# Making the weighted one-hot of the second key with one fp32 instruction per token

## The chip, the cores and the metric

The kernel runs on one core of a Trainium2 chip. The metric is the device time of one execution in microseconds (us); the median of three runs is given. The engines are named as in the profile: PE is the matrix engine (PEld its weight loads), DVE the vector engine, ACT the scalar engine, POOL the gpsimd engine, SP the engine that only issues DMAs.

## The reference

One step of a decoder layer: attention and convolution for 512 prompt tokens and 32 sample tokens (T = 544), then the PEER block on all of them. The change is in PEER:

```python
s1 = jnp.einsum('chk,nk->chn', q[..., :HALF_Q], k1)      # 128 first keys
s2 = jnp.einsum('chk,nk->chn', q[..., HALF_Q:], k2)      # 128 second keys
v1, i1 = lax.top_k(s1, PEER_TOPK)
v2, i2 = lax.top_k(s2, PEER_TOPK)
...
eid = e1 * N_KEYS + e2                                   # 8 heads x 16 experts per token
gate = jax.nn.softmax(sc, axis=-1)
act = jax.nn.gelu(jnp.einsum('chkd,cd->chk', exp_u[eid], xc))
out = jnp.einsum('chk,chkd->cd', gate * act, exp_v[eid])
```

## The kernel before

For 400 of the tokens (DT = 400) the kernel doesn't gather experts. It multiplies all 16384 experts with all of these tokens and weighs the result with a table of gates: for each token a 128 x 128 matrix that holds at (first key, second key) the gate of that expert, and zero nearly everywhere. The "gates' stage" makes this table. A token has 128 slots (8 heads x 16), and they lie on the 128 partitions: `e1T`, `e2T` and `wT` hold for each slot (row) and token (column) the first key, the second key and the gate. The table of one token is the product of two one-hot matrices, 128 slots x 128 keys each: `hot` (1 where the key is the slot's first key) and `placed` (the slot's gate where the key is its second key). PE multiplies them with one fp32 matmul a token (L1519), which the profile shows as two records.

DVE and ACT make these matrices in batches of TB = 8 tokens, BATCHES = 50, in the loop `for n in range(BATCHES)` of the vector engine's program:

- DVE makes `hot_b` (L2067), the bf16 one-hot of the first keys of 8 tokens: `count`, a bf16 row 0..127 (each number twice), compared with `e1b`, the bf16 copy of the first keys. ACT widens it to fp32 `hot` (L1648).
- DVE makes `here` (L2070), the same for the second keys with `e2b`.
- DVE makes `placed` (L2074), fp32: `here` times the gate of its slot and token.

`hot` and `placed` have HOTS = 3 buffers, so batch n's `placed` waits for the matmuls of batch n-3 (`g_done`). `hot_b` has 2 buffers (`hot_made`). `here` has one, and `placed` waits for `here_made` of its own batch.

PE's program takes 40 tokens (5 batches) as a block of 10. Four tokens share a bank of PSUM, which ACT copies to `staged` (L1669); a DMA takes each block to `gates_kept`, and another to `gate`. In blocks 1 to 8 PE also computes one slice of the dense activations (L1483, 24 matmuls of 400 columns, 12 after 20 tokens and 12 after 40), for which ACT rounds `u_high` and DVE makes `u_low` (L2051), once every 5 batches. Before batch HOTS = 3, DVE waits for the last activation that came before the stage (`a_done`, L1470) and makes `h_low` in 8 instructions. On DVE all of this is in program order:

```python
for n in range(BATCHES):
    if n == HOTS:
        dve.wait_ge(a_done, WHOLE)
        split_h()
    if n % (GB // TB) == 2 and n // (GB // TB) in range(1, IN_GATES + 2):
        split_u(WHOLE + n // (GB // TB) - 1, (n // (GB // TB) - 1) % 2)
```

After the stage come the 32 groups over the experts. They load `gate` and need the stored table: the loads of `vv` (expert_v) and POOL's gathers wait for `gates_stored`, DVE's first product `gel<-gel,gate` for `gates_copied`. POOL has nothing to do in the gates' stage.

Of the kernel before, what the change touches and what calls it, by code (L numbers as in the profile page):

```python
# [17 lines left out]
BF16 = mybir.dt.bfloat16  # L18
U32 = mybir.dt.uint32
ALU = mybir.AluOpType  # L20
# [3 lines left out]
P = 128  # L24
# [27 lines left out]
PH, TOPK, NK = 8, 16, 128  # L52
# [14 lines left out]
DT = T - P - GS  # L67
END = P + DT
# [4 lines left out]
TB = 8  # L73
BATCHES = DT // TB
HOTS = 3
# [128 lines left out]
def wait(eng, sem, value):  # L204

    if not (isinstance(value, int) and value <= 0):
        eng.wait_ge(sem, value)
# [26 lines left out]
def spread(ap, shape):  # L234
    return ap.to_broadcast(shape)
# [809 lines left out]
def route(nc, d, s):  # L1045


    with ExitStack() as ctx:
        base = Region(nc, -(-nc.sbuf_base // 32) * 32, GEL_AT)
        e1T, e2T, wT = (base(n, [P, T]) for n in ("e1T", "e2T", "wT"))  # L1050
# [4 lines left out]
        iota_f = base("iota_f", [P, NK])  # L1055
# [21 lines left out]
        sem = lambda n: ctx.enter_context(nc.semaphore(n))  # L1077
# [42 lines left out]
        making = Region(nc, v_at + 2 * NK * GB * 4, GEL_AT)  # L1120
# [1 line left out]
        h0s = yT[:, :, 0:P]  # L1122
        assert KEPT >= 2
        spare = [Region(nc, s.catT_at + 4 * (m * T + P), s.catT_at + 4 * (m + 1) * T) for m in range(2)]
        e1b, e2b = (spare[0](n, [P, DT], BF16) for n in ("e1b", "e2b"))
        count = spare[1]("count", [P, NK, 2], BF16)
        hot = making("hot", [P, HOTS, TB, NK])
        placed = making("placed", [P, HOTS, TB, NK])
        hot_b = making("hot_b", [P, 2, TB // 2, NK, 2], BF16)
        here = making("here", [P, TB // 2, NK, 2], BF16)  # L1130
        p_high = sb("p_high", [P, 2 * CG, DT], F32R)
        p_low = sb("p_low", [P, 2 * CG, DT], F32R)
        dots = sb("dots", [P, FETCHED])
# [40 lines left out]
        u_rounded, u_split = sem("u_rounded"), sem("u_split")  # L1174
        early_in = [sem(f"early_in{b}") for b in range(EARLY_BUFS)]
        gates_copied = [sem(f"gates_copied{b}") for b in range(2)]
        hot_made, here_made, placed_made = sem("hot_made"), sem("here_made"), sem("placed_made")
        keys_made = sem("keys_made")
        v_rounded, v_split = sem("v_rounded"), sem("v_split")
        p_rounded, p_split = sem("p_rounded"), sem("p_split")  # L1180
# [206 lines left out]
        def _(pe):  # L1387
# [138 lines left out]
            def weigh(part, gg, m):  # L1526

                g = GROUPS * part + gg
                of, at = m * P // VC, m * P % VC
                if at == 0:  # L1530
                    pe.wait_ge(v_split, VS * g + of + 1)
                if m == 0:
                    pe.wait_ge(p_split, CG * (g + 1))
                if m >= KEPT:
                    wait(pe, y_added, SUMMED * g + m - KEPT - 3)
                known = isinstance(part, int)
                opens = m >= KEPT or known and part == gg == 0
                closes = m >= KEPT or known and (part, gg) == (PARTS - 1, GROUPS - 1)
                out = (y_bank(gg, m) if m >= KEPT else kept_ps[m])[:, 0:DT]
                _, top, rest = piece(part, gg, of)  # L1540
                for c in range(CG):
                    high = p_high[:, CG * (gg % 2) + c]
                    low = p_low[:, CG * (gg % 2) + c]
                    for n, (x, y) in enumerate(((top, high), (top, low), (rest, high))):
                        ins = pe.matmul(out, x[:, c, at:at + P], y, start=(opens and c == 0 and n == 0),  # L1545
                                        stop=(closes and c == CG - 1 and n == 2))
                ins.then_inc(v_done, 1)
# [254 lines left out]
        def _(dve):  # L1802
# [48 lines left out]
            for n in range(2):  # L1851
                dve.wait_ge(h0s_spread, n + 1)
                k = slice(4 * n, 4 * n + 4)
# [124 lines left out]
            for lo, hi, r in parts:  # L1978
                for i in range(lo, hi):
                    ins = nc.vector.tensor_tensor(shift[0:r, i], tops[0:r, i], spread(tops[0:r, i, :, 0:1], [r, PH, TOPK]),  # L1980
                                                  ALU.subtract)
# [26 lines left out]
            for n, (lo, hi, r) in enumerate(parts):  # L2008
                dve.wait_ge(gate_step, 4 + n + 1)
                for i in range(lo, hi):  # L2010
                    inv = gsum[0:r, i].rearrange("p (h o) -> p h o", o=1)
                    ins = nc.vector.tensor_tensor(tops[0:r, i], tops[0:r, i], spread(inv, [r, PH, TOPK]), ALU.mult)
# [5 lines left out]
            take_slots(1, e2T)  # L2018
            dve.wait_ge(slot_taken, 2)
            nc.vector.tensor_copy(e1b[:], e1T[:, P:END]).then_inc(keys_made, 1)  # L2020
            nc.vector.tensor_copy(e2b[:], e2T[:, P:END]).then_inc(keys_made, 1)

            dve.wait_ge(slot_turned, 3)
            take_slots(2, wT)
            dve.wait_ge(slot_taken, 3)
            dve.wait_ge(keys_made, 3)

            dve.wait_ge(picks_spread, 1)
            dve.wait_ge(picks_step, 3)
# [12 lines left out]
            def for_batch(x, n):  # L2042

                x = x[:, n * TB:(n + 1) * TB].rearrange("p (g o t) -> p g o t", o=1, t=2)
                return spread(x, [P, TB // 2, NK, 2])

            counts = spread(count[:].rearrange("p (o k) t -> p o k t", o=1), [P, TB // 2, NK, 2])
# [5 lines left out]
            def split_h():  # L2053
                for k in range(KT):
                    low(h_low[:, k, P:END], h2T[:, k, P:END], h_high[:, k], h_rounded, k + 1).then_inc(h_split, 1)

            def split_u(q, par):
                low(u_low[:, par], u[:, par], u_high[:, par], u_rounded, q - WHOLE + 1).then_inc(u_split, 1)
# [7 lines that stand above are left out]
                wait(dve, hot_made, n - 1)  # L2066
                nc.vector.tensor_tensor(hot_b[:, n % 2], counts, for_batch(e1b, n), ALU.is_equal  # L2067
                                        ).then_inc(hot_ready, 1)
                wait(dve, placed_made, n)
                nc.vector.tensor_tensor(here[:], counts, for_batch(e2b, n), ALU.is_equal).then_inc(here_made, 1)  # L2070
                wait(dve, g_done, TB * (n - HOTS + 1))
                dve.wait_ge(here_made, n + 1)
                w = wT[:, P + n * TB:P + (n + 1) * TB].rearrange("p (g t o) -> p g t o", t=2, o=1)
                nc.vector.tensor_tensor(placed[:, n % HOTS].rearrange("p (g t) k -> p g t k", t=2),  # L2074
                                        here[:].rearrange("p g k t -> p g t k"),
                                        spread(w, [P, TB // 2, 2, NK]), ALU.mult).then_inc(placed_made, 1)

            def split_v(part, gg, m):
                x, high, rest = piece(part, gg, m)
# [148 lines left out]
def build(nc, d):  # L2228

    with ExitStack() as ctx:  # L2230
        def kept(stack, name, shape, dt=F32):
            return stack.enter_context(nc.sbuf_tensor(name, shape, dt))

        s = Names()
        s["ident"] = kept(ctx, "ident", [P, P])
        s["catT_at"] = -(-nc.sbuf_base // 32) * 32
        s["catT"] = s["yT"] = kept(ctx, "catT_then_yT", [P, KT, T])
        with ExitStack() as first:
            s["qT"] = kept(first, "qT", [P, PAIRS, T])
            s["kT_at"] = -(-nc.sbuf_base // 32) * 32  # L2240
            s["kT"] = kept(first, "kT", [P, PAIRS, T])
            s["v_at"] = -(-nc.sbuf_base // 32) * 32
            s["v"] = kept(first, "v", [P, TILES, AW])
            s["gp"] = kept(first, "gp", [P, 2, TAPS - 1 + SEQ])
            s["gs"] = kept(first, "gs", [P, 2, DEC_B, TAPS - 1 + DEC_T])
            s["y"] = s.catT[:, PAIRS:KT]
            s["cw"], s["cb"] = kept(first, "cw", [P, 2, TAPS]), kept(first, "cb", [P, 2])
            s["pmask_in"] = ctx.enter_context(nc.semaphore("pmask_in"))
            s["cleared"] = []
            project(nc, d, s)  # L2250

            s["wo"] = nc.alloc_sbuf_tensor_at("wo", [P, KT, D], F32, offset=s.wo_at)
            s["wo_in"] = ctx.enter_context(nc.semaphore("wo_in"))
            mix(nc, d, s)
        route(nc, d, s)
# [65 lines left out]
```

## Time and profile before

| what | value |
|---|---|
| time, median of 3 runs | 1778.33 us (1776.22 to 1783.37) |
| profiled execution, its span | 1778.6 us |
| PE busy | 1714.8 us (96%) |
| DVE busy | 1434.8 us (81%) |
| ACT busy | 630.4 us (35%) |
| POOL busy | 463.6 us (26%) |
| gates' stage, first `hot_b` to last L1519 matmul | 625.89 to 769.23 us of the span |

Times in the rows are us from the start of the span. A row of the timeline gives the start of an instruction or of a run of equal ones, their time in total, and at its end in brackets the time that the engine idled before it and who released it. Instructions of DVE overlap: one starts a little before the end that the trace gives for the one ahead, so the distance from start to start, not the duration, is what an instruction takes of the engine.

### The profile page before, as it was taken

The page shows a single profiled execution, that of the slowest core. Times are in us where ns is not written, and L with a number is a line of the kernel's source. Part 1 is how long each engine was busy: PE and PEld are TensorE (multiplying, and loading weights), DVE is VectorE, ACT ScalarE, POOL GpSimd, SP SyncE. Part 2 cuts the span into 40 slices and gives each one's busy share as a digit, 9 for nine tenths or more (in the row PEclk, how much of TensorE's full clock was granted, in tenths as well). Part 3 has the DMA queues.
Part 4 walks back from the last instruction along what each step waited for, and adds up shares of the span by engine and source line. Part 5 has one row for each costly group of instructions (what it writes and reads, how often), then busy time and mean ns, then how long its engine had stood idle before and what let it go on. Part 6 is the DMA issues. An engine that isn't in the chain of part 4 may idle for free.

```text
span 1778.6 us, 26294 instructions
## 1 busy us (share of the span) xinstructions
PE 1714.8 (96%) x9429; PEld 1521.3 (86%) x9429; DVE 1434.8 (81%) x3037; ACT 630.4 (35%) x1040; POOL 463.6 (26%) x510
## 2 busy tenths in 40 slices
PE   7999889999999999989999999999999999999997
PEld 5777664576776579989999999999999999999996
DVE  5888452269999999957888888888888888888997
ACT  5323451211111267853333333333333333323333
POOL 1000000002223300013444444444433333323440
PEclk9999999999999999999999999999999999999999
DMA  8313703032220338888889888989998898987893
GB/s 272 115 67 125 275 31 113 33 126 72 72 72 24 104 95 249 247 247 309 298 309 322 302 307 313 316 301 308 320 319 300 309 321 302 312 302 268 305 346 103
DMA packets 200213, 396.99 MB, mean 223 GB/s; under 512 B 14927, under 2 KB 132717, under 8 KB 198669
## 3 DMA queue, kind: packets, MB, share of 16 engines
q1 hardware_dynamic: 158613, 244.29, 41.0%
q0 software_dynamic: 41472, 151.01, 24.0%
q8 instruction: 77, 1.26, 0.3%
q14 instruction: 51, 0.42, 0.1%
HBM read 359.55 MB, written 34.29 MB: 221 GB/s over the span
## 4 chain that ended last, share of the span: by engine, by line
PE 70%; DVE 9%; DMA 3%; ACT 1%; issue 1%; DVEq 0%; SPq 0%; POOLq 0%; ACTq 0%
PE bank L1545 29%; PE bank L1483 21%; PE bank L1470 7%; PE bank L1423 6%; PE bank L1401 3%; DVE placed L2074 3%; DMA vv<-in_v 2%; PE bank L1459 1%; DVE u_low L2051 1%; PE bank L1519 1%; DVE here L2070 1%; DVE hot_b L2067 1%; DMA rows<-in_u_rows,row_u 1%; DVE rows L2118 1%; ACT v_high L1686 1%
## 5 line engine op out<-in xcount | busy, mean ns | idle before, releaser
L1545 PE MATMUL bank<-p_high,v_high 128*128 128x400 f32 x880 | 302.5, 344 | 3.6 <-DVE v_low L2051 3.6
L1545 PE MATMUL bank<-p_high,v_low 128*128 128x400 f32 x880 | 304.2, 346 | 0.0
L1545 PE MATMUL bank<-p_low,v_high 128*128 128x400 f32 x880 | 303.7, 345 | 0.0
L1483 PE MATMUL bank<-h_high,u_high 128*128 128x400 f32 x832 | 285.4, 343 | 6.2 <-DVE u_low L2051 5.5
L1483 PE MATMUL bank<-h_high,u_low 128*128 128x400 f32 x832 | 286.6, 344 | 0.0
L1483 PE MATMUL bank<-h_low,u_high 128*128 128x400 f32 x832 | 285.8, 343 | 0.0
L1786 POOL DMA_INDIRECT rows<-in_u_rows,row_u x144 | 199.1, 1383 | 276.2 <-DVE dots L2118 228.9
L1786 POOL DMA_INDIRECT rows<-in_v,row_u x144 | 178.4, 1239 | 306.4 <-DVE y L2127 260.0
L1692 ACT CAST p_high<-gel 128x400 fp32r<-128x400 f32 x128 | 66.8, 527 | 353.0 <-DVE gel L2097 345.4
L2051 DVE TENSOR_TENSOR v_low<-vv,v_high 128x1024 fp32r<-128x1024 f32 x110 | 134.6, 1224 | 58.8 <-ACT v_high L1686 58.5
L1545 PEld LDWEIGHTS bank<-p_high,v_high 128*128 128x128 f32 x880 | 165.1, 188 | 5.8 <-DVE v_low L2051 4.8
L2051 DVE TENSOR_TENSOR u_low<-u,u_high 128x1024 fp32r<-128x1024 f32 x122 | 148.8, 1220 | 23.2 <-ACT u_high L1653 16.6
L1545 PEld LDWEIGHTS bank<-p_high,v_low 128*128 128x128 f32 x880 | 166.3, 189 | 0.0
L1545 PEld LDWEIGHTS bank<-p_low,v_high 128*128 128x128 f32 x880 | 165.2, 188 | 0.0
L2127 DVE SCALAR_TENSOR_TENSOR y<-rows,dots,y 128x1024 f32<-128x1024 f32 x128 | 163.6, 1286 | 0.0
L1483 PEld LDWEIGHTS bank<-h_high,u_high 128*128 128x128 f32 x832 | 156.1, 188 | 8.4 <-DVE u_low L2051 7.5
L1483 PEld LDWEIGHTS bank<-h_high,u_low 128*128 128x128 f32 x832 | 156.2, 188 | 0.0
L1483 PEld LDWEIGHTS bank<-h_low,u_high 128*128 128x128 f32 x832 | 156.1, 188 | 0.0
L2118 DVE CUSTOM_DVE_ANT_0 rows<-rows,h 128x1024 f32<-128x1024 f32 x128 | 155.0, 1218 | 1.2 <-DMA rows<-in_u_rows,row_u 1.2
L1686 ACT CAST v_high<-vv 128x1024 fp32r<-128x1024 f32 x110 | 115.4, 1049 | 95.1 <-DMA vv<-in_v 95.0
L1470 PE MATMUL bank<-h2T,early 128*128 128x400 f32 x384 | 131.4, 502 | 0.0
L2051 DVE TENSOR_TENSOR p_low<-gel,p_high 128x400 fp32r<-128x400 f32 x128 | 72.3, 576 | 65.9 <-ACT p_high L1692 63.3
(254 smaller groups left out, 2919.9 us busy)
## 6 DMA issues: line engine op xcount, KB each, us to landing
vv<-in_v SPq DMA_DIRECT2D x110, 512.0 KB, 7.5
u<-in_uT SPq DMA_DIRECT2D x104, 512.0 KB, 4.5
gate<-gates_kept SPq DMA_DIRECT2D x30, 800.0 KB, 7.8
gates_kept<-staged SPq DMA_DIRECT2D x9, 2560.0 KB, 11.5
early<-in_uT SPq DMA_DIRECT2D x24, 512.0 KB, 3.4
w_in_sb<-in_w_in SPq DMA_DIRECT2D x9, 1024.0 KB, 8.3
u<-in_v SPq DMA_DIRECT2D x18, 512.0 KB, 5.7
wq<-in_w_q SPq DMA_DIRECT2D x16, 512.0 KB, 3.5
```

The lines of the kernel that those rows point to most:

```text
L1401: ins = pe.matmul(banks[b][0:ROWS[i]], catT[:, k, cols(i)], wo[:, k, n * 512:(n + 1) * 512], start=(k == 0), stop=(k == KT - 1))
L1423: ins = pe.matmul(banks[2 * half + z][:, 0:HT], wq[:, b, k], h2T[:, k, z * HT:(z + 1) * HT], start=(k == 0), stop=(k == KT - 1))
L1470: ins = pe.matmul(a_ps[q % 2][:, 0:DT], early[:, q % EARLY_BUFS, k], h2T[:, k, P:END], start=(k == 0), stop=(k == KT - 1))
L1483: ins = pe.matmul(a_ps[par][:, 0:DT], x[:, par, k], y, start=(k == 0 and n == 0), stop=(k == KT - 1 and n == 2))
L1545: ins = pe.matmul(out, x[:, c, at:at + P], y, start=(opens and c == 0 and n == 0), stop=(closes and c == CG - 1 and n == 2))
L1686: nc.scalar.copy(high, x).then_inc(v_rounded, 1)
L1692: nc.scalar.copy(p_high[:, CG * (gg % 2) + c], slot(part, gg, c)).then_inc(p_rounded, 1)
L1786: nc.gpsimd.indirect_dma_start(rows[:, r % ROW_BUFS], None, table, bass.IndirectOffsetOnAxis(ap=row_u[:, s_:s_ + 1], axis=0)).then_inc(fet ...
L2051: return nc.vector.tensor_tensor(part, whole, high.bitcast(F32), ALU.subtract)
L2074: nc.vector.tensor_tensor(placed[:, n % HOTS].rearrange("p (g t) k -> p g t k", t=2), here[:].rearrange("p g k t -> p g t k"), spread(w, [ ...
L2118: nc.vector.tensor_tensor_reduce(out=row, in0=row, in1=h, scale=1.0, scalar=0.0, op0=ALU.mult, op1=ALU.add, accum_out=dots[:, s_:s_ + 1]). ...
L2127: nc.vector.scalar_tensor_tensor(out=acc, in0=row, scalar=dots[:, s_:s_ + 1], in1=acc, op0=ALU.mult, op1=ALU.add).then_inc(row_used, 1)
```

## The change

`placed` is made by eight instructions a batch, one a token. Each compares the fp32 row `iota_f` (0..127) with the token's column of `e2T` (one value a partition) and multiplies by its column of `wT`. `here`, its semaphore and the bf16 copy `e2b` go away.

```diff
-        e1b, e2b = (spare[0](n, [P, DT], BF16) for n in ("e1b", "e2b"))
+        e1b = spare[0]("e1b", [P, DT], BF16)
...
-        here = making("here", [P, TB // 2, NK, 2], BF16)
...
-        hot_made, here_made, placed_made = sem("hot_made"), sem("here_made"), sem("placed_made")
+        hot_made, placed_made = sem("hot_made"), sem("placed_made")
...
             nc.vector.tensor_copy(e1b[:], e1T[:, P:END]).then_inc(keys_made, 1)
-            nc.vector.tensor_copy(e2b[:], e2T[:, P:END]).then_inc(keys_made, 1)
...
-            dve.wait_ge(keys_made, 3)
+            dve.wait_ge(keys_made, 2)
...
                 nc.vector.tensor_tensor(hot_b[:, n % 2], counts, for_batch(e1b, n), ALU.is_equal
                                         ).then_inc(hot_ready, 1)
-                wait(dve, placed_made, n)
-                nc.vector.tensor_tensor(here[:], counts, for_batch(e2b, n), ALU.is_equal).then_inc(here_made, 1)
                 wait(dve, g_done, TB * (n - HOTS + 1))
-                dve.wait_ge(here_made, n + 1)
-                w = wT[:, P + n * TB:P + (n + 1) * TB].rearrange("p (g t o) -> p g t o", t=2, o=1)
-                nc.vector.tensor_tensor(placed[:, n % HOTS].rearrange("p (g t) k -> p g t k", t=2),
-                                        here[:].rearrange("p g k t -> p g t k"),
-                                        spread(w, [P, TB // 2, 2, NK]), ALU.mult).then_inc(placed_made, 1)
+                for z in range(TB):
+                    t = P + n * TB + z
+                    ins = nc.vector.tensor_scalar(placed[:, n % HOTS, z], iota_f[:], e2T[:, t:t + 1], wT[:, t:t + 1],
+                                                  ALU.is_equal, ALU.mult)
+                ins.then_inc(placed_made, 1)
```

On DVE, this stood at batches 5 to 7, around the first `u_low` of the stage, before the change:

```order
L2067 TENSOR_TENSOR hot_b<-count,e1b 128x1024
L2070 TENSOR_TENSOR here<-count,e2b 128x1024
L2074 TENSOR_TENSOR placed<-here,wT 128x1024
L2067 TENSOR_TENSOR hot_b<-count,e1b 128x1024
L2070 TENSOR_TENSOR here<-count,e2b 128x1024
L2074 TENSOR_TENSOR placed<-here,wT 128x1024
L2051 TENSOR_TENSOR u_low<-u,u_high 128x1024
L2067 TENSOR_TENSOR hot_b<-count,e1b 128x1024
L2070 TENSOR_TENSOR here<-count,e2b 128x1024
L2074 TENSOR_TENSOR placed<-here,wT 128x1024
```

At the same place on DVE the changed kernel has these rows (its lines are numbered up to four lower; `x8` is eight instructions in a row):

```order
L2065 TENSOR_TENSOR hot_b<-count,e1b 128x1024
L2070 TENSOR_SCALAR placed<-iota_f,e2T,wT 128x128 x8
L2065 TENSOR_TENSOR hot_b<-count,e1b 128x1024
L2070 TENSOR_SCALAR placed<-iota_f,e2T,wT 128x128 x8
L2049 TENSOR_TENSOR u_low<-u,u_high 128x1024
L2065 TENSOR_TENSOR hot_b<-count,e1b 128x1024
L2070 TENSOR_SCALAR placed<-iota_f,e2T,wT 128x128 x8
```

Nothing changes place: `here` and `placed` of a batch have become eight instructions of 128 elements, and `u_low` stays after the same batch. The order of PE, ACT, POOL and SP is the same in both.

## Rows read from the trace of the kernel before

**Rows 1.** The page's first part: busy time of each engine.

```profile
span 1778.6 us, 26294 instructions
PE 1714.8 (96%) x9429; PEld 1521.3 (86%) x9429; DVE 1434.8 (81%) x3037; ACT 630.4 (35%) x1040; POOL 463.6 (26%) x510
```

**Rows 2.** Busy time of each engine by stretch, granted clock, DMA share.

```profile
640.00:660.00 20.00, 16.50 (x127) 15.69 (x128) 19.27 (x25) 15.06 (x23) 0.00 (x0) 1.00 0.47 140
660.00:760.00 100.00, 99.22 (x754) 97.59 (x753) 96.24 (x116) 80.96 (x125) 0.00 (x0) 1.00 0.79 234
```

**Rows 3.** Who waited for whom, 626 to 770 us (total, times, longest).

```profile
PEld bank L1519 <- DVE placed L2074: 8.8, 15, 1.8
DVE h_low L2051 <- PE bank L1470: 0.5, 1, 0.5
```

**Rows 4.** Timeline of DVE over one block.

```profile
675.51 1.22 DVE L2051 TENSOR_TENSOR u_low<-u,u_high 128x1024 fp32r<-128x1024 f32 x1
676.64 0.68 DVE L2067 TENSOR_TENSOR hot_b<-count,e1b 128x1024 bf16<-128x1024 bf16 x1
677.25 0.68 DVE L2070 TENSOR_TENSOR here<-count,e2b 128x1024 bf16<-128x1024 bf16 x1
678.03 1.23 DVE L2074 TENSOR_TENSOR placed<-here,wT 128x1024 f32<-128x1024 bf16 x1
679.18 0.68 DVE L2067 TENSOR_TENSOR hot_b<-count,e1b 128x1024 bf16<-128x1024 bf16 x1
...
684.84 0.68 DVE L2070 TENSOR_TENSOR here<-count,e2b 128x1024 bf16<-128x1024 bf16 x1
...
689.31 1.22 DVE L2051 TENSOR_TENSOR u_low<-u,u_high 128x1024 fp32r<-128x1024 f32 x1
```

**Rows 5.** Timeline of PE and its weight loads in the same block.

```profile
679.31 0.97 PEld L1519 LDWEIGHTS bank<-placed,hot 128*128 128x128 f32 x8 [0.30 <-DVE placed L2074]
682.49 4.74 PE L1519 MATMUL bank<-placed,hot 128*128 128x128 f32 x40
```

**Rows 6.** Timeline of DVE where the stage begins.

```profile
623.45 0.36 DVE L2021 CAST e2b<-e2T 128x400 bf16<-128x400 f32 x1
623.73 0.69 DVE L1999 COPY wT<-bank 128x512 f32<-128x512 f32 x1
632.14 1.22 DVE L2074 TENSOR_TENSOR placed<-here,wT 128x1024 f32<-128x1024 bf16 x1
633.89 0.58 DVE L2051 TENSOR_TENSOR h_low<-h2T,h_high 128x400 fp32r<-128x400 f32 x1 [0.52 <-PE bank L1470]
```

**Rows 7.** Timeline where the stage ends.

```profile
765.90 1.23 DVE L2074 TENSOR_TENSOR placed<-here,wT 128x1024 f32<-128x1024 bf16 x1
767.18 2.05 PE L1519 MATMUL bank<-placed,hot 128*128 128x128 f32 x16 [0.48 <-DVE placed L2074]
769.29 0.95 POOL L1774 MEMSET y0s<- 128x1024 f32 x1 [155.09 <-PE bank L1519]
772.15 0.57 DVE L2097 TENSOR_TENSOR gel<-gel,gate 128x400 f32<-128x400 f32 x1 [5.03 <-DMA gate<-staged]
```

**Rows 8.** Timeline of DVE around instructions with two scalars read from memory.

```profile
64.79 0.99 DVE L577 TENSOR_SCALAR catT_then_yT<-gp,cw,cb 128x512 f32<-128x512 f32 x2
65.69 1.22 DVE L494 TENSOR_TENSOR w_low<-w_in_sb,w_high 128x1024 fp32r<-128x1024 f32 x1
241.20 0.73 DVE L1008 TENSOR_SCALAR yn<-yt,mv,lr 128x256 f32<-128x256 f32 x2
241.85 0.41 DVE L920 CUSTOM_DVE_ANT_0 pr<-s_ps,pmask 128x256 f32<-128x256 f32 x1
```

**Rows 9.** The same two by line and form (busy us, mean ns).

```profile
L577 DVE TENSOR_SCALAR catT_then_yT<-gp,cw,cb 128x512 f32<-128x512 f32 x2 | 1.0, 538 | 0.0
L1008 DVE TENSOR_SCALAR yn<-yt,mv,lr 128x256 f32<-128x256 f32 x4 | 1.5, 406 | 0.0
```

**Rows 10.** Timeline of DVE around an instruction with one scalar from memory.

```profile
73.77 1.40 DVE L580 SCALAR_TENSOR_TENSOR catT_then_yT<-gp,cw,catT_then_yT 128x512 f32<-128x512 f32 x2
75.09 1.22 DVE L494 TENSOR_TENSOR w_low<-w_in_sb,w_high 128x1024 fp32r<-128x1024 f32 x1
```

**Rows 11.** Instructions whose scalars are constants, POOL idle and POOL busy.

```profile
391.23 0.19 DVE L1914 TENSOR_SCALAR bits<-ci 128x80 uint32<-128x80 uint32 x1
391.33 0.20 DVE L1915 TENSOR_SCALAR bits<-ci 128x80 uint32<-128x80 uint32 x1
594.78 5.81 POOL L1761 TENSOR_TENSOR hit<-hit,keyf 128x256 bf16<-128x256 bf16 x10
597.31 2.18 DVE L1914 TENSOR_SCALAR bits<-ci 128x80 uint32<-128x80 uint32 x1
599.42 0.66 DVE L1915 TENSOR_SCALAR bits<-ci 128x80 uint32<-128x80 uint32 x1
```

## Prediction

> **What bounds the kernel now.** I read the page's busy times first. PE is busy 96% of the span and DVE 81% [rows 1], which would make an edit on DVE look free. So the next view is busy time by stretch, for the gates' stage alone. From 640 to 660 us DVE is busy 19.27 of 20 us and PE 16.50; from 660 to 760 us they are at 96.24 and 99.22 of 100 [rows 2]. Both look full, and the shares don't say which one paces the other. The waits do: in 626 to 770 us the weight loads of L1519 wait 15 times and 8.8 us in total for `placed`, while the only wait of DVE in that stretch is 0.5 us, before `h_low` [rows 3]. DVE never waits for PE or ACT after that.
>
> The timeline of one block says the same in detail. DVE goes from one `u_low` at 675.51 to the next at 689.31, a block of 13.80 us in which every instruction follows the one ahead [rows 4]. A batch is 679.18 - 676.64 = 2.54 us: 0.61 from `hot_b` to `here`, 0.78 from `here` to `placed` (it needs `here`'s end, so 0.68 plus a handover), 1.15 to the next `hot_b`. `u_low` takes 1.13, and 5 x 2.53 + 1.13 is the 13.80. PE waits once in this block, 0.30 us [rows 5]; so its own work for a block is about 13.50 us, only 2% less. DVE is the bound of the whole stage, with PE close behind it. The stage's end hangs on DVE too: the last `placed` starts at 765.90 and ends at 767.13, PE starts its last 16 records 0.05 us later after a wait of 0.48, and what follows (POOL's memset, the DMA of `gate` and DVE's product at 772.15 after 5.03 us of idling) comes behind these matmuls [rows 7]. So every microsecond on DVE from batch 3 on moves the rest of the program.
>
> **The change, part by part.**
>
> Removed per batch: `here` and the old `placed`, that is all from the start of `here` to the next `hot_b`: 679.18 - 677.25 = 1.93 us. `hot_b` keeps its 0.60 (the block's sum makes a batch 2.53, so the 0.61 read off here is a rounding).
>
> Added per batch: eight TENSOR_SCALAR of 128 fp32 elements with two scalars read from memory. They break even at 1.93 / 8 = 0.241 us from start to start. No instruction before has just this size. Two have the same form (fp32 from on-chip memory to on-chip memory, two operations, both scalars a column of memory). L577, with 512 elements: two of them take 65.69 - 64.79 = 0.90, so 0.45 each from start to start. L1008, 256 elements: two in 0.65, so 0.325 each [rows 8]. Their durations are 538 and 406 ns, a difference of 132 ns for 256 elements or 0.516 ns an element [rows 9]; that is two elements in the time in which L2051 or `placed` handle one (1.22 us for 1024 is 1.2 ns an element with everything, [rows 4]). Going down another 128 elements: duration 406 - 66 = 340 ns. The overlap with the next one is 538 - 450 = 88 and 406 - 325 = 81 ns, so from start to start 340 - 84 = 0.256 us. The start distances alone give 0.325 - 0.0625 = 0.262, and with L577's as the base 0.45 - 384 x 0.516 = 0.252. I take 0.256: three quarters of it, about 0.19 us, is a fixed cost, which eight small instructions pay eight times.
>
> Why that fixed cost is believable: with scalars that are constants, an 80-element instruction is followed by the next after 0.10 us [rows 11]; less 80 x 0.516 = 0.041, that is 0.06 fixed. With one scalar from memory, L580 takes (75.09 - 73.77) / 2 = 0.66 for 512 elements at one a step [rows 10]; less 512 x 1.03 (twice 0.516) it is 0.13 fixed. With two, L577's 0.45 less 512 x 0.516 is 0.19. Each scalar read from memory adds about 0.06 us.
>
> Sum for a batch: 0.603 + 8 x 0.256 = 2.65 us against 2.53, so +0.12. From both sides: the lower bound is the constants' price, 0.06 + 128 x 0.516 = 0.126 us, which gives 1.61 a batch; the upper is one element a step instead of two, 0.256 + 0.066 = 0.322, which gives 3.18. I take the value between from the two rows that share the form, since the only things they don't share are the size, inside a straight line, and the first operation (a comparison here).
>
> The two rows of this form put the fixed part at 0.19 us [rows 8]. The Trainium skill, page "VectorE: DVE Perf Modes", section on the TRN2 errata, gives an SBUF-to-SBUF instruction of DVE 58 cycles plus the elements over the mode's rate, with no term for scalars read from memory; for 128 elements at two a cycle of 0.96 GHz that is an estimate of 0.127 us, a batch of 1.62 us and so rival B's time. The same section advises tiles of 512 elements or more, since small ones pay the fixed part each; that part of the rule speaks against this change.
>
> Where the sum counts: 47 of the 50 batches. The first three stand before `h_low`, where DVE idles 0.52 us for PE [rows 6]. They get 3 x 0.12 = 0.36 longer; the `e2b` cast that goes away gives back 623.73 - 623.45 = 0.28 just before them, so the idle time covers the rest and costs nothing. (Without that cover it would be 0.08 us.) 47 x 0.12 = 5.6 us. The last batch fits too: from `hot_b` to the end of the last instruction 0.60 + 7 x 0.256 + 0.34 = 2.73, now 0.60 + 0.78 + 1.23 = 2.61.
>
> Waits that the change touches: the wait for `g_done` moves 0.78 us forward within the batch, to where `here` stood. In the tightest batch `here` starts at 684.84 [rows 4] and needs, as `placed` of three batches on, the first 8 of the 40 records that PE starts at 682.49; at 4.74 / 40 a record these end at about 683.5 [rows 5]. The margin is 1.3 us, and grows as DVE gets slower. So no new wait. The wait on `here_made` goes; it is in the 1.93. Its handover of about 0.1 us a batch is all that the removal of a dependence gives. ACT (81 of 100 us, [rows 2]) waits for DVE already and loses nothing. PE's matmuls, DMAs and their order don't change; PE just waits more: 14.4 us a block for 13.5 of work. Its granted clock was full also in 640 to 660, when it was busy 16.50 of 20 [rows 2], so I count nothing there.
>
> Sum: +5.6 us, from 1778.6 to 1784.2 for the profiled execution. The median of the runs, 1778.33, is 0.3 below that execution's span, so I predict 1783.9 us.
>
> **The rivals.**
>
> A: the main case, start to start 0.250 to 0.268 us, +3 to +10 us, 1781 to 1788.
>
> B: faster. If the reads of the two scalars are hidden behind the instruction ahead when eight of them stand in a row with nothing between, the distance is the constants' 0.126 us, the batch 1.61, and PE becomes the bound. Then the waits of L1519's weight loads for `placed`, 8.8 us in total [rows 3], are all there is to win: 1778.3 - 8.8 = 1769.5 or a little above, since a part of the waits at the start stays. The same time comes out for any distance well below 0.23, where the block falls under PE's 13.5. For it: the constants' price is a measured one, and it leaves open how much of the rest another instruction can cover. Against it: both L577 and L1008 stand in pairs back to back, and the first of a pair hides nothing for the second [rows 8].
>
> C: clearly slower. If the comparison makes the instruction run one element a step, it takes 0.322 us, the batch 3.18, +0.65 x 47 = +30.6 and 1.2 more before `h_low` (3 x 0.65 - 0.28 - 0.52), together 1810. It decides from 0.265 us on (+0.19 a batch is 0.5%). Nothing in the rows speaks for it but that all rows of the form have other operations.
>
> D: slower by POOL. An instruction of this kind took 0.19 us with POOL idle and 2.18 us when POOL was at work [rows 11]. In the stage POOL is idle for 155.09 us until the last matmul [rows 7], so the cover is complete; if it were gone, one such stall of 2 us a batch would cost some 90 us. I give it almost nothing.
>
> **How the numbers follow.** A measurement of this kernel tells about 0.5% from no change, that is 8.9 us: 1769.4 and 1787.2. Chances: A 0.75, of which 0.10 ends above 1787.2 (a distance of 0.265 or more, or scatter of the runs); B 0.15, of which 0.05 goes below 1769.4; C and D together 0.10. So faster 0.05, within 0.5% 0.75, slower 0.20. The range 1770 to 1790 holds A and most of B, and leaves out C, D and an edge of B, about 0.15. A's own range is 1781 to 1788.
>
> **What would show it.** In the changed profile: TENSOR_SCALAR `placed` with a mean of about 340 ns and 0.256 us from start to start; a batch of 2.65 us, a block from `u_low` to `u_low` of 14.4 us; no wait of DVE but that before `h_low`, about 0.4 us; PE waiting for `placed` about 0.9 us in each block, and in 660 to 760 us busy a few us less; the last L1519 matmul at about 774.8 instead of 769.2, and everything behind it later by the same. The prediction is wrong if the mean is under 300 ns or over 380, if DVE waits for `g_done`, or if the stretch behind the stage gives part of the delay back.

## The result and the profile after

| | median | runs | profiled execution, span |
|---|---|---|---|
| before | 1780.88 us | 20 (1776.22 to 1784.13) | 1778.6 us |
| changed | 1784.34 us | 20 (1781.07 to 1788.76) | 1784.0 us |

The ratio of changed to before is 1.0024, 95% interval 1.0016 to 1.0033: the change makes the kernel 4.3 us slower (2.9 to 5.9), within the 0.5% that was called no change. 5.6 us were forecast, 1783.9 us for the median and 1784.2 us for the profiled execution. The forecast stood on a median before of 1778.33 us, over three runs; over twenty it is 1780.88.

The page's first part answers to [rows 1]: DVE has 299 instructions and 11.4 us of busy time more.

```profile
span 1784.0 us, 26546 instructions
PE 1713.6 (96%) x9429; PEld 1522.4 (85%) x9429; DVE 1446.2 (81%) x3336; ACT 632.4 (35%) x1040; POOL 464.9 (26%) x510
```

Busy time by stretch of the changed kernel (PE, PEld, DVE, ACT, POOL, granted clock, DMA share, GB/s), against [rows 2]. From 660 to 760 us DVE has become full, and PE, 99.22 of 100 us before, has 95.02, at a granted clock that stays full.

```profile
660.00:760.00 100.00, 95.02 (x725) 93.38 (x724) 100.00 (x322) 77.91 (x118) 0.00 (x0) 1.00 0.79 233
```

The waits from 626 to 776 us, against [rows 3], and under them those of the weight loads from 660 to 762 us alone. PE's weight loads wait 14.4 us for `placed` in place of 8.8. Those 6.3 us in 7 waits are 0.9 us once a block. DVE waits for nobody but once, before `h_low`.

```profile
PEld bank L1518 <- DVE placed L2070: 14.4, 15, 1.9
DVE h_low L2049 <- PE bank L1469: 0.2, 1, 0.2
```

```profile
PEld bank L1518 <- DVE placed L2070: 6.3, 7, 0.9
```

The timeline of DVE over one block, against [rows 4]. A batch is 679.33 - 676.68 = 2.65 us, a block from `u_low` to `u_low` 689.92 - 675.54 = 14.38. From the first of the eight to the next `hot_b` it is 2.05 us, or 0.256 each.

```profile
675.54 1.33 DVE L2049 TENSOR_TENSOR u_low<-u,u_high 128x1024 fp32r<-128x1024 f32 x1
676.68 0.80 DVE L2065 TENSOR_TENSOR hot_b<-count,e1b 128x1024 bf16<-128x1024 bf16 x1
677.28 2.25 DVE L2070 TENSOR_SCALAR placed<-iota_f,e2T,wT 128x128 f32<-128x128 f32 x8
679.33 0.80 DVE L2065 TENSOR_TENSOR hot_b<-count,e1b 128x1024 bf16<-128x1024 bf16 x1
...
689.92 1.36 DVE L2049 TENSOR_TENSOR u_low<-u,u_high 128x1024 fp32r<-128x1024 f32 x1
```

The stage's beginning and end in the timeline, against [rows 6, 7].

```profile
632.34 2.03 DVE L2049 TENSOR_TENSOR h_low<-h2T,h_high 128x400 fp32r<-128x400 f32 x4 [0.22 <-PE bank L1469]
...
766.14 2.49 DVE L2070 TENSOR_SCALAR placed<-iota_f,e2T,wT 128x128 f32<-128x128 f32 x8
768.18 1.04 DVE L2065 TENSOR_TENSOR hot_b<-count,e1b 128x1024 bf16<-128x1024 bf16 x1
768.78 2.49 DVE L2070 TENSOR_SCALAR placed<-iota_f,e2T,wT 128x128 f32<-128x128 f32 x8
771.33 2.05 PE L1518 MATMUL bank<-placed,hot 128*128 128x128 f32 x16 [0.60 <-DVE placed L2070]
```

This closes the account of the two profiled executions. From `h_low` to the last matmul of the stage it was 769.23 - 633.89 = 135.34 us, and is 773.38 - 632.34 = 141.04: the stage costs 5.7 us. Ahead of it the changed kernel's execution came 1.5 us earlier to `h_low`, and behind it took 1010.6 us in place of 1009.4. Together 5.7 - 1.5 + 1.2 = 5.4, the difference of the spans.

Two of these terms need a word. The 1.5 us may not be chance. In all five profiled executions with the new form (the changed kernel, e1, e2, e3 and e8 below) the stage's first matmul starts 1.3 to 2.0 us earlier than before's 633.7; in the five others with the old form it starts between 1.2 us earlier and 1.1 later. The lead is there at 320 us already, in the projection behind the attention, where no instruction was changed. Whether the change gives something back ahead of the stage, and whether that is why 20 runs show 4.3 us and not 5.7, stays open. The times do not bear it out: take the stage and the distance behind it (in the table below) from a kernel's time against before, and what is left is -0.2 to -2.2 us with the new form and -0.5 to -1.6 with the old. The 1.2 us behind the stage have a candidate: from 810 to 820 us the changed kernel's granted clock is 0.83, after PE had waited 1.9 us for `v_low`; in before's execution it is 1.00 there.

```profile
810.00:820.00 10.00, 8.32 (x37) 8.33 (x38) 8.69 (x13) 4.25 (x6) 4.06 (x3) 0.83 0.57 172
```

### The profile page after: what moved, and what is told of

Its sections match the earlier page's. It is cut to its first block, busy times and chain, and to the rows that moved or that the text cites. A ratio compares the mean times of both kernels' runs of the same rounds, so it can differ in the third digit from the quotient of the medians.

```text
span 1784.0 us, 26546 instructions
## 1 busy us (share of the span) xinstructions
PE 1713.6 (96%) x9429; PEld 1522.4 (85%) x9429; DVE 1446.2 (81%) x3336; ACT 632.4 (35%) x1040; POOL 464.9 (26%) x510
## 4 chain that ended last, share of the span: by engine, by line
PE 48%; DVE 4%; DMA 3%; ACT 1%; issue 1%; SPq 0%; DVEq 0%; POOLq 0%
PE bank L1544 27%; PE bank L1482 20%; DMA vv<-in_v 1%; DVE rows L2114 1%; DMA rows<-in_u_rows,row_u 1%; DVE u_low L2049 1%; DMA u<-in_v 1%; ACT v_high L1685 0%; DVE catT_then_yT L2102 0%; DVE v_low L2049 0%; DVE gel L2093 0%; ACT u_high L1652 0%; DVE x_back L2182 0%; ACT p_high L1691 0%; DMA u<-in_uT 0%
## 6 DMA issues: line engine op xcount, KB each, us to landing
gates_kept<-staged SPq DMA_DIRECT2D x9, 2560.0 KB, 11.4
```

## Experiments

Two lengths are read from each profile: the stage, from the start of its first matmul to the end of its last, and the distance from that end to the first `v_low` (L2051 of before), which is what happens just behind it. Both are of the one profiled execution of each kernel, in us. Times are ratios to the kernel before, whose median is 1780 to 1781 us in all of them.

| kernel | ratio (95%) | us against before | stage | end to first `v_low` |
|---|---|---|---|---|
| before | | | 135.55 | 24.2 |
| changed | 1.0024 (1.0016 to 1.0033) | +4.3 | 141.24 | 24.5 |
| e1_one_constant | 0.9974 (0.9960 to 0.9988) | -4.6 | 130.65 | 26.7 |
| e2_two_constants | 0.9977 (0.9966 to 0.9988) | -4.1 | 128.97 | 27.9 |
| e3_ninth | 1.0102 (1.0086 to 1.0119) | +18.2 | 153.78 | 24.4 |
| e4_here_early | 0.9993 (0.9982 to 1.0004) | -1.2 | 131.46 | 28.5 |
| e5_here_early_u_first | 0.9967 (0.9955 to 0.9979) | -5.9 | 131.46 | 24.0 |
| e6_all_four | 0.9978 (0.9969 to 0.9988) | -3.9 | 132.35 | 24.0 |
| e7_u_first_alone | 0.9996 (0.9984 to 1.0008) | -0.7 | 135.58 | 24.0 |
| e8_pool_at_work_after | 1.0142 (1.0127 to 1.0158) | +25.3 | 161.32 | 24.4 |
| e9_pool_at_work_before | 1.0118 (1.0089 to 1.0146) | +21.0 | 157.21 | 24.2 |

### What an instruction costs: one and two constants

```diff
-nc.vector.tensor_scalar(placed[:, n % HOTS, z], iota_f[:], e2T[:, t:t + 1], wT[:, t:t + 1],
+nc.vector.tensor_scalar(placed[:, n % HOTS, z], iota_f[:], 5.0, wT[:, t:t + 1],     # e1
+nc.vector.tensor_scalar(placed[:, n % HOTS, z], iota_f[:], 5.0, 0.5,                # e2
```

> The changed kernel, but each of the eight instructions compares with the constant 5.0 in place of the token's second key; the gate is still read from memory. The gates' table is therefore not the right one. Theory S (each scalar that is read from memory adds 0.06 us to an instruction of DVE, and DVE paces the stage): 0.19 us from start to start in place of 0.256, a batch of 0.60 + 8 x 0.19 = 2.13 us; DVE's block 11.8 us falls below PE's 13.5, so PE becomes the bound, its waits for placed shrink to some 1 us, and the time is 7 to 9 us below the kernel before. Rival N (the fixed 0.19 us is a price of the instruction itself, whatever its scalars): 0.256 us again and the time of the changed kernel, 4 us above the kernel before.

> The changed kernel, but both scalars are constants (compare with 5.0, multiply by 0.5), so neither the second key nor the gate is used. Theory S: 0.126 us from start to start, a batch of 1.61 us, and since PE is the bound already with one constant, the same time as with one constant within 1 us. Rival N: 0.256 us and 4 us above the kernel before. A second rival, E (DVE's pace doesn't set the stage's length, the change cost time in another way): the instructions get faster but the time stays within 2 us of the changed kernel.

Timeline of DVE with one constant, then with two:

```profile
687.38 1.65 DVE L2070 TENSOR_SCALAR placed<-iota_f,wT 128x128 f32<-128x128 f32 x8
688.95 0.69 DVE L2065 TENSOR_TENSOR hot_b<-count,e1b 128x1024 bf16<-128x1024 bf16 x1
```

```profile
685.56 1.17 DVE L2070 TENSOR_SCALAR placed<-iota_f 128x128 f32<-128x128 f32 x8
```

One constant: (688.95 - 687.38) / 8 = 0.196 us from start to start. Two: 1.17 us for eight, whose last takes about 0.22 (the group's mean), so (1.17 - 0.22) / 7 = 0.136. With both scalars read from memory it is 0.256. Each scalar read from memory costs 0.060 us, and rival N falls. The comparison adds little, if anything: with constants this instruction takes 0.136 us, and 0.126 was worked out from rows without one. Rival E falls too, since the time moved with the instruction.

The size of the gain was expected at 7 to 9 us and is 4 to 5. In the stage e1 wins 4.9 us and e2 6.6, and PE is the bound in both: from 660 to 740 us it is busy 80.00 of 80 us, DVE 72.11 and 59.22.

```profile
660.00:740.00 80.00, 80.00 (x614) 79.39 (x613) 72.11 (x273) 65.52 (x102) 0.00 (x0) 1.00 0.83 248
```

```profile
660.00:740.00 80.00, 80.00 (x615) 79.46 (x615) 59.22 (x270) 65.49 (x101) 0.00 (x0) 1.00 0.83 244
```

So e2's time is e1's within 1 us, as expected. Its stage is 1.7 us shorter, but from the stage's end to `v_low` it takes 1.2 us longer.

In e2, DVE now waits for others, for `g_done` in `placed` and for ACT's `hot`:

```profile
DVE hot_b L2065 <- ACT hot L1647: 13.1, 17, 1.2
DVE placed L2070 <- PE bank L1518: 12.9, 8, 1.7
```

### A ninth instruction

```diff
+                t = P + n * TB
+                nc.vector.tensor_scalar(ninth[n % 3][:], iota_f[:], e2T[:, t:t + 1], wT[:, t:t + 1], ALU.is_equal, ALU.mult)
                 for z in range(TB):
```

> The changed kernel with a ninth instruction of the same form in each batch, ahead of the eight, whose result nobody reads. Theory S with DVE as the bound: 47 batches x 0.256 = 12.0 us more than the changed kernel, about 16 us over the kernel before, a batch of 2.90 us. Rival E: less than half of that, since PE has its own work of 13.5 us a block to do meanwhile.

DVE's timeline (the ninth's tile is shown as `more`):

```profile
674.17 0.68 DVE L2066 TENSOR_TENSOR hot_b<-count,e1b 128x1024 bf16<-128x1024 bf16 x1
...
677.08 0.68 DVE L2066 TENSOR_TENSOR hot_b<-count,e1b 128x1024 bf16<-128x1024 bf16 x1
677.68 0.33 DVE L2070 TENSOR_SCALAR more<-iota_f,e2T,wT 128x128 f32<-128x128 f32 x1
677.94 2.13 DVE L2073 TENSOR_SCALAR placed<-iota_f,e2T,wT 128x128 f32<-128x128 f32 x8
```

The batch takes 2.91 us (677.08 - 674.17), the stage 12.5 us more than the changed kernel's (153.78 - 141.24), the time 18.2 (15.3 to 21.2) against 4.3 us over the kernel before, so 13.9 more, for 12.0 expected. In this direction a microsecond on DVE is a microsecond of the kernel's time, within the noise, and nothing is given back just behind the stage.

### The other direction: take the wait out of the old batch

The old batch lost 0.78 - 0.60 us between `here` and `placed` because one waited for the end of the other. e4 keeps the old instructions and puts `here` first, in two buffers that lie in `yT`. POOL therefore clears these rows of `yT` behind the stage, and DVE waits there until it has.

```diff
+                wait(dve, placed_made, n - 1)
+                nc.vector.tensor_tensor(here(n), counts, for_batch(e2b, n), ALU.is_equal).then_inc(here_made, 1)
                 wait(dve, hot_made, n - 1)
                 nc.vector.tensor_tensor(hot_b[:, n % 2], counts, for_batch(e1b, n), ALU.is_equal
                                         ).then_inc(hot_ready, 1)
-                wait(dve, placed_made, n)
-                nc.vector.tensor_tensor(here[:], counts, for_batch(e2b, n), ALU.is_equal).then_inc(here_made, 1)
...
             pool.wait_ge(g_done, DT)
+            nc.gpsimd.memset(yT[:, KEPT:KT, P:END], 0.0).then_inc(y_zero, 1)    # moved from ahead of the stage
...
+            dve.wait_ge(y_zero, 1)    # DVE, behind its last batch
```

> The kernel before with here made ahead of hot_b, in two buffers (they lie in rows of yT, whose clearing by POOL moves behind the stage), so that placed doesn't have to wait for the end of the instruction right ahead. Theory S with DVE as the bound: the step from here to placed falls from 0.78 to 0.60 us, a batch takes 2.35 us, DVE's block 12.9 us, less than PE's 13.5. PE becomes the bound and 6 to 9 us of its 8.8 us of waits go: ratio to the kernel before about 0.996. Rival E: no change in time. A third way: the step keeps its length, since the semaphore's wait itself is what costs, and nothing changes.

DVE's timeline (`here` lies in `catT_then_yT`):

```profile
675.00 0.69 DVE L2070 TENSOR_TENSOR catT_then_yT<-count,e2b 128x1024 bf16<-128x1024 bf16 x1
675.60 0.69 DVE L2072 TENSOR_TENSOR hot_b<-count,e1b 128x1024 bf16<-128x1024 bf16 x1
676.20 1.22 DVE L2077 TENSOR_TENSOR placed<-catT_then_yT,wT 128x1024 f32<-128x1024 bf16 x1
677.34 0.69 DVE L2070 TENSOR_TENSOR catT_then_yT<-count,e2b 128x1024 bf16<-128x1024 bf16 x1
```

The batch is 2.34 us, as expected, and the stage 4.1 us shorter. But the time is the same as before: the gain is gone within 29 us behind the stage (28.5 in place of 24.2 to the first `v_low`). The chain of waits shows where. Before:

```profile
769.88 2.19 DMA gate<-staged
...
772.76 0.53 ACT p_high L1692
773.29 0.96 ACT u_high L1653
774.27 1.24 DVE u_low L2051
775.55 4.62 PE bank L1483 x24
...
787.12 4.63 PE bank L1483 x24
```

And in e4:

```profile
766.86 3.43 DMA gate<-staged
...
771.08 0.53 ACT p_high L1691
771.61 0.95 ACT u_high L1652
...
772.59 1.24 DVE u_low L2054
...
773.87 6.18 PE bank L1482 x24
...
786.97 6.19 PE bank L1482 x24
```

Three pieces have grown: the DMA of the last `gate` takes 3.43 us in place of 2.19, and two sets of 24 matmuls take 6.18 and 6.19 in place of 4.62 and 4.63. That is 1.24 + 1.56 + 1.56 = 4.4 us, all of the stage's gain. POOL's clearing isn't what delays: it ends at 768.37, before the `gate` lands at 770.28. Ahead of the two slow sets PE idled 2.4 and 2.6 us for `u_low` (1.5 at most before). Its granted clock, full in this stretch before (first row), falls to half for a part of e4's (second and third):

```profile
770.00:780.00 10.00, 8.97 (x48) 8.46 (x48) 3.72 (x6) 3.55 (x5) 0.25 (x1) 1.00 0.51 148
770.00:780.00 10.00, 7.62 (x34) 7.26 (x33) 5.15 (x7) 3.45 (x5) 0.00 (x0) 0.83 0.63 184
780.00:790.00 10.00, 7.42 (x37) 7.07 (x36) 2.86 (x4) 3.21 (x6) 0.47 (x1) 0.92 0.79 238
```

### Undo what gives it back

e5 is e4 with the first rounding of `u` behind the stage moved ahead of the first product with the gates, on every engine; e7 is the kernel before with this edit alone:

```diff
     if not weigh:
         heavy.append(("w", VS))
+        heavy.insert(0, heavy.pop(heavy.index(("u", 1))))
```

> here ahead of hot_b as in e4_here_early, and behind the stage the first rounding of u stands ahead of the first product with the gates in the order of all engines, so it no longer waits for the DMA of gate. What e4 won in the stage (4.1 us) was gone 26 us behind it: the gate landed 3.4 us after its issue in place of 2.2, ACT's u_high stood behind p_high, which waited for it, PE idled, and two sets of 24 matmuls took 6.2 us in place of 4.6 at a granted clock of one half in part. Theory G (the gain is given back there): PE's wait ahead of the second dense activation goes or shrinks to under 1 us, at least one of the two slow sets is fast again, and the time is 3 to 6 us below the kernel before. Rival L (later loads, vv and the stored table, take the gain anyway): within 1.5 us of the kernel before, as e4.

> The kernel before with only the first rounding of u moved ahead of the first gate product. Theory G: PE's waits behind the stage fall by about 1 us, so the time is 0 to 2 us below the kernel before; the stage itself stays DVE's and keeps its 135.5 us. Rival: this edit alone explains what e5 gains, then e7 equals e5.

The four kernels make a square: before 0, `here` early alone -1.2, `u` first alone -0.7, both -5.9 us. Each edit by itself gives nothing that can be told from zero (e4's and e7's intervals hold 1). Together they give 5.9 us, of which 4.1 are the shorter stage. That is 4.0 us more than the two alone add up to, with an uncertainty of about 3.6 worked out from the three intervals (each some 2 us to either side, each against its own runs of before), so the effect is clear of the noise, but not by much. Rival L falls: later loads do not take this gain. Chain of e5:

```profile
769.21 4.12 DMA u<-in_uT
...
775.71 6.20 PE bank L1483 x24
```

PE's wait ahead of the second set is gone. One of 2.2 us stands ahead of the third, and that set is still slow (6.20); the next is fast again. e7, whose stage is no shorter, has such a wait of 2.2 us too, and a granted clock of 0.83 behind it from 780 to 790 us. So that slow set comes with the new order, and not with the shorter stage. e5 beats both kernels: 5.9 us below before, 10 below the changed one.

e6 adds two edits to e5, which makes four with the ones above (what else makes the halves of the store is left out):

```diff
-                if n == HOTS:
+                if n == HOTS + 2:
                     dve.wait_ge(a_done, WHOLE)
...
+                if b == NB - 2:
+                    store_half(b, 0)
+                elif b == NB - 1:
+                    store_half(b - 1, 1)
+                else:
```

> e5 with two more edits: h_low is made two batches later (before batch 5 in place of 3), so that PE has batches 3 and 4 while DVE makes it; and the store of the stage's ninth block is cut in two, with the second half behind the last gate's DMA. Theory G: PE's waits in the first blocks (5 us before, 4 in e4) fall by 1 to 3 us, the last gate lands in 2.2 us again, and the time is 5 to 9 us below the kernel before. Rival L: the second half of that store delays the loads of vv by what was won, and the time is that of e5 or above.

It is 3.9 us below before, short of the 5 to 9 that theory G expected, and 2 us behind e5. The two edits are not apart in this run. One of theory G's signs came: with the first half of the store over, the last `gate` lands in 2.3 us, in place of 3.43 in e4.

```profile
gate<-staged SPq DMA_DIRECT2D x1, 160.0 KB, 2.3
```

The other did not. PE's waits for `placed` should have fallen by 1 to 3 us; they are 4.3 us in total and once 2.6 (e5: 3.3 us), and the stage is 0.9 us longer, which points to the later `h_low`. Which of the two edits costs the rest wasn't tried.

### POOL at work during the stage

In both kernels DVE also waits behind its last batch until POOL is through:

```diff
+            for x in range(100):
+                if x % 2 == 0:
+                    pool.wait_ge(hot_ready, x // 2 + 1)
+                wait(pool, busy, x - 3)
+                nc.gpsimd.tensor_copy(yT[:, 4 + x % 4, P:END], yT[:, 3, P:END]).then_inc(busy, 1)
+            pool.wait_ge(busy, 100)
...
+            dve.wait_ge(y_zero, 2)
```

> The changed kernel with two copies of 400 elements a batch by POOL during the stage, in rows that hold zeros. Theory P (instructions of the new form need something that POOL holds while it works, as the 0.19 and 2.18 us of one instruction before showed): each copy stalls DVE by about its own length, 0.5 to 1 us, so a batch gets 1 to 2 us longer and the time 45 to 90 us. Rival: POOL and DVE don't touch each other here, and the time is that of the changed kernel within 2 us.

> The kernel before with the same two copies of 400 elements a batch by POOL during the stage as e8. e8 lost 21 us to the changed kernel, about 0.44 us a batch or 0.22 for each copy of 0.52 us. Theory P (the new form, with one source and two elements a step, is what POOL's work gets in the way of; the old instructions read two sources, one element a step or bf16): the old batch stays at 2.53 us and the time within 2 us of the kernel before. Rival Q (any instruction of DVE is held while POOL copies): 0.4 us a batch here too, about 20 us over the kernel before.

Timeline of e8, the changed kernel, and of e9, the kernel before, each with these copies:

```profile
676.43 0.68 DVE L2072 TENSOR_TENSOR hot_b<-count,e1b 128x1024 bf16<-128x1024 bf16 x1
677.03 2.55 DVE L2077 TENSOR_SCALAR placed<-iota_f,e2T,wT 128x128 f32<-128x128 f32 x8
677.17 1.04 POOL L1777 COPY catT_then_yT<-catT_then_yT 128x400 f32<-128x400 f32 x2 [2.02 <-DVE hot_b L2072]
679.49 0.68 DVE L2072 TENSOR_TENSOR hot_b<-count,e1b 128x1024 bf16<-128x1024 bf16 x1
```

```profile
675.81 1.00 DVE L2074 TENSOR_TENSOR hot_b<-count,e1b 128x1024 bf16<-128x1024 bf16 x1
...
678.79 1.00 DVE L2074 TENSOR_TENSOR hot_b<-count,e1b 128x1024 bf16<-128x1024 bf16 x1
...
679.85 2.38 POOL L1778 COPY catT_then_yT<-catT_then_yT 128x400 f32<-128x400 f32 x2 [0.60 <-DVE hot_b L2074]
```

The changed batch grows from 2.65 to 3.06 us (679.49 - 676.43), the old one from 2.53 to 2.98 (678.79 - 675.81). Theory P falls: the new form is no more exposed than the old one. In e9 the copies suffer too, two take 2.38 us where they take 1.04 in e8. My 1 to 2 us a batch was wrong as well, and so was the rival, which had no loss at all; it is 0.4. The two kernels lose 21 us each, for stages 20.1 and 21.7 us longer, so the delay again passes into the time in full.

## Why the prediction was right, and where a step of it missed

**DVE is the bound of the stage: right.** A ninth instruction a batch lengthened the stage by 12.5 us for 12.0 worked out, and PE's waits grew from 0.30 to 0.90 us a block while DVE waited for nobody.

**The price of the instruction: right.** 0.256 us was taken from L577 and L1008 [rows 8, 9], and 0.256 was measured. The explanation behind it, 0.06 us for each scalar read from memory, was an argument from different instructions; e1 and e2 show it in the same one (0.256, 0.196, 0.136). The Trainium skill, page "VectorE: DVE Perf Modes", section on the TRN2 errata, prices an SBUF-to-SBUF instruction of DVE at 58 cycles plus the elements over the mode's rate, from which, at two elements a cycle, an estimate of 0.127 us comes for 128 elements. The trace agrees nearly for constants (e2: 0.136) and not for two scalars from memory (0.256); there the measurement decides.

**Batches and block: right.** 2.65 and 14.38 us for 2.65 and 14.4. That the three batches ahead of `h_low` are covered fits: 0.22 us of idling was left there, for 0.44 worked out. The move of the wait for `g_done` made no new wait.

**The sum: right in the stage, a little high in the time.** 5.7 us in the profile for 5.6 worked out; 4.3 (2.9 to 5.9) over 20 runs of each kernel. Three things in this closeness are luck, at least in part. In the stage two small errors cancel: the 5.7 us are 5.2 us from `h_low` to the last `hot_b` (135.84 for 130.62), a little under 0.12 a batch, and 0.5 in the last batch, whose last instruction ends late, where 0.12 was worked out. The profiled span came within 0.2 us of the forecast because 1.5 us less ahead of the stage and 1.2 more behind it nearly cancel. And the median came within 0.4 us of 1783.9 because the kernel before turned out 2.5 us slower over twenty runs than over the three that the forecast stood on. The last `hot_b` of the kernel before:

```profile
764.51 0.68 DVE L2067 TENSOR_TENSOR hot_b<-count,e1b 128x1024 bf16<-128x1024 bf16 x1
```

**The test by mean duration: wrong.** I wrote that a mean over 380 ns would show the prediction wrong. The mean over the stage is 516 ns; in the first batches it is 349.

```profile
L2070 DVE TENSOR_SCALAR placed<-iota_f,e2T,wT 128x128 f32<-128x128 f32 x396 | 114.3, 516 | 0.0
```

```profile
L2070 DVE TENSOR_SCALAR placed<-iota_f,e2T,wT 128x128 f32<-128x128 f32 x24 | 6.4, 349 | 0.0
```

The starts stay 0.256 us apart all the same, up to the last batches (768.18 - 766.14 = 2.04 for eight), so a duration was the wrong thing to test by where starts are the price.

**Rival B: its price was wrong.** I gave a faster DVE all 8.8 us for which PE's weight loads wait for `placed`, 1769.5 us, and said that every microsecond moves what follows. e1, e2 and e4 made the stage 4.9, 6.6 and 4.1 us shorter and the time 4.6, 4.1 and 1.2. Two steps of that failed. The first is the price in the stage. In e1 and e4 3.2 and 4.1 us of these waits stay, all ahead of 655 us, where the stage begins; in e2 only 0.4 us stay, and yet the stage gains 6.6 us and not 8.4, so a weight load's wait isn't worth its full length. The second is what follows, which isn't paced by the stage alone. When the stage ends sooner, the store of its ninth block is still under way (in e4 it lands at 769.30), the last `gate` lands later, ACT's `u_high` stands behind `p_high` that waits for it, and PE idles into a lower clock. That the store is what delays the `gate` rests on e6 alone, where other things changed too. The rule "one to one" held for delays (e3, e8, e9) and not for gains.

**Rival D: its price was wrong for copies, and so was what it says of the form.** 2 us a batch and 90 us were read off one instruction beside ten POOL operations of another kind [rows 11]; two copies a batch cost 0.4 us a batch, in the old form as in the new. What POOL's operations of rows 11 would cost here wasn't tried.

Open: rival C, one element a step, was excluded by the measured 0.256 us and needed no run. Why the drop of the clock came twice in e4 and once in e5 wasn't taken apart from the idle time ahead of it, and whether the changed kernel's earlier start of the stage is its own doing wasn't tried.

## What to carry to other kernels

Price small vector instructions by the distance between their starts in rows of the same form, and count the scalars that they read from memory: here an instruction of 128 fp32 elements took 0.136 us with constants, 0.196 with one such scalar and 0.256 with two, so eight of them cost more than the two large instructions that they replaced. Where one large instruction waits for the end of the one just ahead, look first for something to put between them: 0.19 us a batch came back that way. A gain at one engine's bound has to be followed past the end of the stage, since the next thing in line (here a DMA issued while a store was under way, and a rounding queued behind a product) can take all of it, and two edits whose gains alone could not be told from zero gave 5.9 us together.

## What the runs showed that I had not expected

- In the changed kernel's profile the durations of DVE's records grow over the stage (eight `placed` take 2.14 us at 624.68 and 2.49 us at 768.78), those of `hot_b` with them (0.69 to 1.04), while their starts keep their distance. The last record's end is right all the same: PE starts 0.06 us behind it. So the last instruction does end later, by some 0.35 us, and that much of the stage's 5.7 us comes from it. Why the durations grow is open. In the profile of e3, with more instructions of the same kind, they don't grow (2.13 us at 677.94).
- A set of 24 matmuls took 6.2 us in place of 4.6 where the granted clock fell to half (1.2 in place of 2.4 GHz) for a part of it, after PE had waited 2.2 to 2.6 us (e4, e5); so a wait there cost 1.6 us more than itself.
- Two copies by POOL a batch cost DVE 0.4 us; beside the changed kernel's small instructions a copy took 0.52 us, beside the old large ones more than twice as long (1.19).
